# Expert weights in 24 loads of 1 MB per pair in place of 12 of 2 MB

## The diff under test

Each load of 2 MB becomes two of 1 MB, 8 KB per partition and contiguous in HBM. The ring has sixteen parts, each with a semaphore of its own for arrival, and `moe_free` counts parts. Gate and up: the first load of a chunk holds the columns of output banks 0 and 2 (the first 512 of gate and of up), the second those of banks 1 and 3. Down: each load holds one chunk. The host lays the weights out accordingly. The semaphore `gu_half` gives way to the count of `moe_free`. The order of the matmuls stays.

```diff
-LOADS = 12
-UPL = 8
+LOADS = 24
+UPL = 16
+PARTS = 16
...
+    def part_of(k):
+        return ORDER[k % PARTS // 2], slice(k % 2 * PIECE, (k % 2 + 1) * PIECE)
...
-    moe_in = [sem(f"moe_in{k}") for k in range(RING)]
+    moe_in = [sem(f"moe_in{k}") for k in range(PARTS)]
...
-            sp.dma_start(ring[:, s, :], src).then_inc(moe_in[s], 16)
+            s, part = part_of(k)
+            sp.dma_start(ring[:, s, part], src).then_inc(moe_in[k % PARTS], 16)
...
                 if s == 0:
-                    eng.wait_ge(gu_half, pair + 1)
+                    eng.wait_ge(moe_free, pair * LOADS + (PARTS + UPL - 1))
                 else:
-                    eng.wait_ge(moe_free, pair * LOADS + (RING + UPL))
+                    eng.wait_ge(moe_free, pair * LOADS + (PARTS + UPL))
...
             for c in range(KC):
-                w = arrived(c)
-                for k in (0, 2, 1, 3):
-                    last = both(bank(k), xgT[:, c, :], w, 0, k * BLKN, c == KC - 1)
-                    if c == KC - 1 and k == 2:
-                        last.then_inc(gu_half, 1)
-                last.then_inc(moe_free, 1)
+                for h in range(2):
+                    w = arrived(2 * c + h)
+                    for j in range(2):
+                        last = both(bank(2 * j + h), xgT[:, c, :], w, j, 0, c == KC - 1)
+                    last.then_inc(moe_free, 1)
...
-            for j in range(LOADS - UPL):
-                w = arrived(UPL + j)
-                eng.wait_ge(aT_ready, pair * 2 + (j // 2 + 1))
-                for c in range(2):
-                    for k in range(NB):
-                        last = both(bank(4 + k), actT[:, 2 * j + c, :], w, c, k * BLKN, j == 3 and c == 1)
+            for c in range(KC):
+                w = arrived(UPL + c)
+                eng.wait_ge(aT_ready, pair * 2 + (c // 4 + 1))
+                for k in range(NB):
+                    last = both(bank(4 + k), actT[:, c, :], w, 0, k * BLKN, c == KC - 1)
                 last.then_inc(moe_free, 1)
```

More of the change, by code:

```diff
@@ L270, in build @@
     rows_ready, xgT_done = sem("rows_ready"), sem("xgT_done")
-    gu_half, glu_ready, sig_ready, lin_ready, mix_ready, act_ready = (
-        sem(n) for n in ("gu_half", "glu_ready", "sig_ready", "lin_ready", "mix_ready", "act_ready"))
+    glu_ready, sig_ready, lin_ready, mix_ready, act_ready = (
+        sem(n) for n in ("glu_ready", "sig_ready", "lin_ready", "mix_ready", "act_ready"))
     sgT_done, sgT_ready, aT_done, aT_ready = sem("sgT_done"), sem("sgT_ready"), sem("aT_done"), sem("aT_ready")
@@ L322, in _, with moe_load @@
                     btab_in, 16)
-        def moe_load(s, m, expert_pair):
+        def moe_load(k, m, expert_pair):
             src = w_moe[bass.ds(expert_pair, 1), m, :, :].rearrange("o p n -> p (o n)")
-            sp.dma_start(ring[:, s, :], src).then_inc(moe_in[s], 16)
+            s, part = part_of(k)
+            sp.dma_start(ring[:, s, part], src).then_inc(moe_in[k % PARTS], 16)
         for k in range(2 * LOADS):
-            s = ORDER[k % RING]
-            if k < RING:
+            s = part_of(k)[0]
+            if k < PARTS:
                 if s == RAW + L_PP % RAW:
@@ L343, in _ @@
                 sp.wait_ge(moe_free, k + 1)
-            moe_load(s, k % LOADS, k // LOADS)
+            moe_load(k, k % LOADS, k // LOADS)
         sp.wait_ge(count_ready, 1)
@@ L349, in _ @@
             for k in range(2 * LOADS):
-                s = ORDER[k % RING]
                 sp.wait_ge(moe_free, i * (2 * LOADS) + (k + 1))
-                moe_load(s, k % LOADS, 2 * (i % (PAIRS // 2)) + k // LOADS)
+                moe_load(k, k % LOADS, 2 * (i % (PAIRS // 2)) + k // LOADS)
         for k in range(2):
-            sp.wait_ge(moe_free, n * (2 * LOADS) + (k + 1))
+            sp.wait_ge(moe_free, n * (2 * LOADS) + 2 * (k + 1))
             sp.dma_start(ring[:, ORDER[k], :], w_pg[:, k * SLOT:(k + 1) * SLOT]).then_inc(ple_in[k], 16)
@@ L632, in expert_pair @@
                 gathered(pair + 1)
-            eng.wait_ge(moe_free, pair * LOADS + (RING + LOADS))
+            eng.wait_ge(moe_free, pair * LOADS + (PARTS + LOADS))
             eng.activation(ysb, bank(4, 2), ACT.Copy).then_inc(y_ready, 1)
@@ L645, in gate_high @@
             eng.wait_ge(ple_in[q // 2], 16)
-            eng.wait_ge(moe_free, n * (2 * LOADS) + (4 if q < 2 else 6))
+            eng.wait_ge(moe_free, n * (2 * LOADS) + (8 if q < 2 else 12))
             eng.activation(hi, raw, ACT.Copy).then_inc(pg_high, 1)
@@ L1225, in _ @@
         eng.wait_ge(mask_ready, 1)
-        eng.matmul(bank(3)[:, 0:E], before, mask[:, 0, :], start=True, stop=True).then_inc(moe_free, RING)
+        eng.matmul(bank(3)[:, 0:E], before, mask[:, 0, :], start=True, stop=True).then_inc(moe_free, PARTS)
         eng.matmul(bank(3)[:, E:2 * E], ones[:, :], mask[:, 0, :], start=True, stop=False)
@@ L1263, in arrived @@
                 k = q * LOADS + m
-                s = ORDER[k % RING]
-                eng.wait_ge(moe_in[s], i * (16 * 2 * LOADS // RING) + 16 * (k // RING + 1))
-                return ring[:, s, :].rearrange("p (e c n) -> p e c n", e=2, n=2 * D if m < UPL else D)
+                s, part = part_of(k)
+                eng.wait_ge(moe_in[k % PARTS], i * (16 * 2 * LOADS // PARTS) + 16 * (k // PARTS + 1))
+                return ring[:, s, part].rearrange("p (e c n) -> p e c n", e=2, n=BLKN if m < UPL else D)
             def both(o, x, w, cw, n0, stop):
@@ L1404 @@
     cuts = _np.cumsum(in_widths())[:-1]
-    up = _np.asarray(inputs["w_gate_up"])[0].reshape(PAIRS, 2, P, UPL, SLOT // 2).transpose(0, 3, 2, 1, 4)
-    down = _np.asarray(inputs["w_down"])[0].reshape(PAIRS, 2, P, LOADS - UPL, SLOT // 2).transpose(0, 3, 2, 1, 4)
-    w_moe = _np.concatenate([up, down], axis=1).reshape(PAIRS, LOADS, P, SLOT)
+    up = _np.asarray(inputs["w_gate_up"])[0].reshape(PAIRS, 2, P, KC, 2, 2, BLKN).transpose(0, 3, 5, 2, 1, 4, 6)
+    down = _np.asarray(inputs["w_down"])[0].reshape(PAIRS, 2, P, KC // 2, 2, D).transpose(0, 3, 4, 2, 1, 5)
+    w_moe = _np.concatenate([up.reshape(PAIRS, UPL, P, PIECE), down.reshape(PAIRS, LOADS - UPL, P, PIECE)], axis=1)
     inputs = dict(inputs, w_moe=w_moe, w_in=_np.concatenate([w.reshape(P, -1) for w in _np.split(w_in, cuts, axis=2)], axis=1),
```

## The program it belongs to

```python
def expert_block(args):
    xe, e = args
    gu = xe @ w_gate_up[e] + b_gate_up[e]          # 1024 x 2048
    glu = jnp.minimum(gu[:, :D_EXPERT], SWIGLU_LIMIT)
    lin = jnp.clip(gu[:, D_EXPERT:], -SWIGLU_LIMIT, SWIGLU_LIMIT)
    act = glu * jax.nn.sigmoid(SWIGLU_ALPHA * glu) * (lin + 1.0)
    return act @ w_down[e] + b_down[e]             # 1024 x 1024
...
h = h + ple_gate * (p[i] @ w_ple_proj[i])
...
return _rmsnorm(h, g_final)
```

## Baseline

| | before |
|---|---|
| time, median of 3 runs | 1209.1 us (1207.06 to 1211.31) |
| profiled execution: time / span | 1209.05 us / 1207.2 us |
| granted TensorE clock, mean | 0.991 |
| PE busy | 1102.5 us (91%) |
| DVE busy | 291.7 us (24%) |
| ACT busy | 233.3 us (19%) |
| HBM read | 448.03 MB, 372 GB/s over the span |
| PE's idle time ahead of the expert matmuls, ended by a load | 47.7 us |

### Its profile

One profiled execution on the slowest core, in us unless ns is written; L12 is line 12 of the kernel. 1 busy time (PEld: TensorE's weight loads), 2 busy tenths in 40 slices (PEclk: granted clock), 3 DMA queues, 4 the chain that ended last, 5 costly groups with the idle time before them and its releaser, 6 DMA issues.

```text
span 1207.2 us, 12264 instructions
## 1 busy us (share of the span) xinstructions
PE 1102.5 (91%) x5040; PEld 510.7 (42%) x5040; DVE 291.7 (24%) x386; ACT 233.3 (19%) x291; POOL 30.8 (3%) x38
## 2 busy tenths in 40 slices
PE   5999999999999999898989999898999898989877
PEld 5987787733333333333332323232323232323235
DVE  4454575511121111111111111111112020202025
ACT  4554644221020110101010101010102010101033
POOL 2400000000000000000000000000000000000001
PEclk8999999999999999999999999999999999999999
DMA  9952247789999999999999999999999999999971
GB/s 298 313 219 97 104 148 262 291 359 427 428 428 427 430 428 426 431 428 427 430 428 427 431 428 427 431 428 427 431 428 427 431 428 427 431 427 427 429 327 53
DMA packets 37300, 449.46 MB, mean 372 GB/s; under 512 B 4191, under 2 KB 7931, under 8 KB 10556
## 3 DMA queue, kind: packets, MB, share of 16 engines
q1 hardware_dynamic: 35536, 444.10, 88.2%
q0 software_dynamic: 784, 2.65, 0.7%
q10 hardware_dynamic: 956, 2.36, 0.7%
HBM read 448.03 MB, written 1.07 MB: 372 GB/s over the span
## 4 chain that ended last, share of the span: by engine, by line
PE 54%; DMA 35%; DVE 8%; issue 2%; ACT 1%; DVEq 0%; SPq 0%; POOLq 0%; POOL 0%; ACTq 0%
DMA ring<-in_w_moe 34%; PE ps L1272 29%; PE ps L1000 6%; PE ps L1002 5%; PE ps L1001 5%; DVE work L943 2%; DVE work L939 2%; DVE work L938 1%; PE ps L1321 1%; PE ps L1244 1%; PE ps L1299 1%; DVE stage L947 1%; PE ps L1072 1%; PE ps L1095 1%; DMA ring<-in_w_in 1%
## 5 line engine op out<-in xcount | busy, mean ns | idle before, releaser
L1272 PE MATMUL ps<-ring,xt 128*64 128x512 f32 x2048 | 453.3, 595 | 47.8 <-DMA ring<-in_w_moe 47.7
L1272 PEld LDWEIGHTS ps<-ring,xt 128*64 128x64 f32 x2048 | 141.7, 137 | 352.2 <-issue 263.0
L1272 PE MATMUL ps<-ring,stage 128*64 128x512 f32 x1024 | 224.1, 595 | 0.0
L1272 PEld LDWEIGHTS ps<-ring,stage 128*64 128x64 f32 x1024 | 72.2, 137 | 145.0 <-issue 145.0
L938 DVE TENSOR_SCALAR work<-ps 128x512 f32<-128x512 f32 x32 | 22.0, 688 | 457.4 <-PE ps L1272 457.4
L622 ACT ACTIVATE work<-work 128x512 f32<-128x512 f32 x32 | 20.2, 630 | 579.0 <-DVE work L938 579.0
L952 DVE TENSOR_TENSOR h<-h,ps 128x1024 f32<-128x1024 f32 x32 | 39.1, 1221 | 326.2 <-PE ps L1321 326.2
L704 DVE TENSOR_TENSOR w_lo<-ring,w_hi 128x2048 fp32r<-128x2048 f32 x31 | 74.0, 2389 | 56.2 <-ACT w_hi L453 56.2
L1000 PE MATMUL ps<-w_hi,x_hi 128*128 128x512 f32 (+1 forms) x192 | 75.3, 392 | 3.7 <-ACT x_hi L568 3.2
L1321 PE MATMUL ps<-stage,late 128*128 128x512 f32 x128 | 58.7, 601 | 18.8 <-issue 17.6
L1001 PE MATMUL ps<-w_hi,x_lo 128*128 128x512 f32 (+1 forms) x192 | 73.9, 385 | 0.0
(11 more groups left out here) (176 smaller groups left out, 745.9 us busy)
## 6 DMA issues: line engine op xcount, KB each, us to landing
ring<-in_w_moe SPq DMA_DIRECT2D x192, 2048.0 KB, 31.5
ring<-in_w_in SPq DMA_DIRECT2D x10, 2048.0 KB, 8.1
ring<-in_w_out SPq DMA_DIRECT2D x2, 2048.0 KB, 7.8
ring<-in_w_ple_gate SPq DMA_DIRECT2D x2, 2048.0 KB, 35.4
ring<-in_w_in SPq DMA_DIRECT2D x3, 1024.0 KB, 9.4
ring<-in_w_gmlp_out SPq DMA_DIRECT2D x1, 2048.0 KB, 7.8
ring<-by_dist SPq DMA_DIRECT2D x1, 1536.0 KB, 12.8
h<-in_x SPq DMA_DIRECT2D x2, 512.0 KB, 4.8
```

The source lines that it names most:

```text
L1272: last = eng.matmul(o[r, :], x[:, r], w[:, e, cw, n0:n0 + BLKN], start=False, stop=stop, skip_group_check=True)
```

## Forecast, written ahead of the run

The prediction took the kernel to be bound from 260 us on by the transfer of expert weights. It summed 1209.1 - 3.2 (ends) + 0.7 (packets and completions) = 1206.6 us, in a range of 1203.4 to 1218.5 us.

## Measured

Slower: a run takes 0.88% more time than it did.

| | before | after |
|---|---|---|
| time, median | 1208.1 us (4 runs, 1207.0 to 1211.3) | 1218.6 us (4 runs, 1218.4 to 1218.9) |
| profiled execution: time / span | 1209.05 / 1207.2 us | 1218.92 / 1217.1 us |
| granted TensorE clock, mean | 0.991 | 0.994 |
| PE busy | 1102.5 us | 1114.0 us |

The change makes the kernel slower: the ratio is 1.0088, with a 95% interval of 1.0071 to 1.0106.

What follows compares the result with a forecast made beforehand.

Steps and rivals of the forecast that it cites:

- The expert stage is bound by the weight stream: From 260 us on, expert-weight transfer sets the time: 4.89 us per 2 MB load against PE's 3.68 us.
- The refills of the ring: At the start, PE frees the first ring part after 8 matmuls, not 16, so refills begin 1.84 us sooner.
- The end begins 1.96 us sooner: At the last pair, eight matmuls run before the other half load lands, so activation and down projection start 1.96 us sooner.
- 3.2 us were counted: Gain from both ends together, allowing that some may be absorbed behind the gate weights: 3.2 us in all.
- Twice the packets and twice the completions: Over the 192 loads, 8 KB rows and doubled completions cost at most 3.2 us; about a fifth, 0.7 us, was taken.
- the bound of 0.05 us: Two early 2048 KB loads, in 4 and 16 KB rows, both land in 7.8 us, bounding 24 extra packets per engine.
- The prediction's strongest way to a slower kernel: In the one queue, 192 more load endings leave gaps of 1% of 4.89 us, 9.4 us; slower had chance 0.32.

## Looking back

### Why the prediction was wrong

The main cause of the slowdown is the smaller row: each data packet costs its DMA engine about 9.4 ns beyond its bytes. A packet is one row, the contiguous piece of a load for one partition. With rows of 8 KB in place of 16 KB, 2 MB of weights take 4.971 us in place of 4.894 us, in a stream that sets the time for 900 us: 13.9 us over the 180 loads of 2 MB in its middle, against 4.1 us that the finer loads gained at its two ends.

The prediction forecast 1206.6 us in a range of 1203.4 to 1218.5 us; it came to 1218.6 us. Point by point:

- **The expert stage is bound by the weight stream, so between the ends only the rate counts.** Right. The engines were fully busy before and after, and the middle of the run grew by 14.33 us as the rate fell from 429 to 422 GB/s.
- **The refills of the ring, the loads into freed parts of it, begin 1.84 us sooner.** Right. The first refill came 3.69 us after PE's first expert matmul and now comes 1.97 us after it, 1.72 us sooner.
- **The end begins 1.96 us sooner, as the activation need not wait for the whole last load.** Right in kind, a little small: from PE's start on the last gate/up load to the end it takes 62.39 us in place of 64.80 us, 2.41 us less. With the smaller rows kept and loads of 2 MB put back it takes 64.85 us, so this gain is the finer load's. That kernel, without the gains at the ends, took 1222.0 us. The two ends gave 4.1 us; 3.2 us were counted.
- **Twice the packets and twice the completions cost 0.7 us over the whole stream, and 3.2 us at most.** This is the step that failed: the middle of the stream took 14.3 us longer, 13.9 us of it by the rate. The bound came from two early loads of 2 MB, one in 4 KB rows and one in 16 KB rows, that both landed in 7.8 us. Each was a load by itself (one, and the median of two), and such times scatter by more than what was sought: in the seven other profiles of this case the first landed in 7.8 to 8.0 us and the second in 7.2 to 7.8 us. The 24 packets between them cost 0.23 us by the rate of a saturated stream, and over all eight profiles the first took 0.35 us longer in the mean; the one profile at hand did not show it. Even by itself the bound of 0.05 us was too tight, as two times that are printed as 7.8 us can lie 0.1 us apart. Single loads of this kind can't bound a cost of 1.5% in a stream.
- **The prediction's strongest way to a slower kernel: each load's ending leaves a gap in the queue, 1215.3 us.** The outcome was on that side, but not by that road. 2 MB loads in 8 KB rows ran at the slow rate, 422 GB/s, with half the endings, and 4 MB loads in 16 KB rows ran at the old rate, 58.73 us for a pair of experts with either load size.

With the measured terms the sum reads 1208.1 - 1.7 - 2.4 + 14.3 = 1218.3 us, and 1218.6 us were measured. It starts from the median of four runs; the prediction had that of three, 1209.1 us.

What tells the packet from its rivals:

| rows | loads | 2 MB take | GB/s, 600 to 900 us |
|---|---|---|---|
| 32 KB (three loads of four) | 4 MB | 4.867 us | 431 |
| 16 KB | 4 MB | 4.894 us | 429 |
| 16 KB | 2 MB | 4.894 us | 429 |
| 8 KB | 2 MB | 4.970 us | 422 |
| 8 KB | 1 MB | 4.971 us | 422 |
| 4 KB | 2 MB | 5.120 us | 410 |

The time follows the row and not the load. It follows neither the addresses in HBM (8 KB rows taken from the old layout, 16 KB apart, ran at 422 GB/s and took 1217.1 us) nor the issuing engine (with at most nine loads under way, issues were back from 1.93 to 0.33 us and the rate was 422 GB/s still).

Per engine and 2 MB there are 8, 16 and 32 data packets with rows of 16, 8 and 4 KB. The steps are 76 ns for 8 packets and 150 ns for 16, so 9.5 and 9.4 ns each. As an estimate, taking off the eight of 16 KB rows leaves 4.894 - 8 x 0.0094 = 4.819 us, or 435.2 GB/s with no packet cost; with the five packets per 2 MB of mostly 32 KB rows it gives 4.866 us, and 4.867 us were measured. The Trainium skill, "DMA: Bandwidth & Descriptors", section "Where 436 GB/s comes from", puts the ceiling of the 16 ports into SBUF at 435.2 GB/s, which this estimate agrees with. The same page of the Trainium skill, in the section "Anatomy of one DMA — SWDGE (gpsimd) path", says "The trn2 sem-write bubble is tiny (~1 cycle)"; by that rule the write that ends a load costs next to nothing, and the pair of 58.73 us with loads of 2 MB and of 4 MB, both issued by SyncE, agrees.

The fixed time lies within the packets' own records. From 600 to 900 us the mean record of a data packet lasts 163.8, 313.7, 614.7 and 1217.1 ns for 4, 8, 16 and 32 KB. Each doubling adds its bytes at 435 to 437 GB/s for 16 engines, and 12 to 14 ns are left over in each record. A packet of 4, 8 or 16 KB takes 160.0, 310.6 or 611.8 ns of the stream, 3 to 4 ns less than its record, so records overlap by that much, and the stream pays the 9 to 10 ns that remain. What in the engine or its port spends them, no run shows.

### What to carry to other kernels

In a stage bound by a saturated load stream, the length of the contiguous row sets the rate: 410, 422, 429 and 431 GB/s for rows of 4, 8, 16 and mostly 32 KB here. To make loads finer, set what the ends gain once (4.1 us here) against the packet cost on every row of the stream (14.3 us); it pays only where the stream is short (by these numbers, an estimate, under 4.1 / 0.077 = 53 loads of 2 MB), or where the rows keep their length. Price a small cost in a stream from rows of a stream: single loads landing alone scatter too much (7.2 to 7.8 us for the same 2 MB here).

### What the runs showed of the hardware

- The ending of a load costs a saturated queue nothing that can be measured: 96 loads of 4 MB in place of 192 of 2 MB, in the same rows, left a pair of experts at 58.73 us.
- A full queue holds the engine that issues. With 16 loads of 1 MB allowed, the median issue by SyncE took 1.93 us, and the chain of waits put 49% of the span on SyncE; with nine allowed it took 0.33 us and the rate stayed at 422 GB/s. Loads and bytes alone don't set how much fits: with eight loads of 2 MB allowed the issue took 0.33 us in 16 KB rows and 4.41 us in 8 KB rows. A chain that runs through a saturated queue's issues names a symptom.
- A row of 32 KB moves as one packet, and such rows moved more than rows of 16 KB: 431 GB/s against 429.
